# First attention stage: two heads' scores moved into the third projection step, output projection entered by groups of heads

**Profiler page.** One profiled execution on the slowest core, in us unless ns is written; L12 is line 12 of the kernel. 1 busy time (PEld: TensorE's weight loads), 2 busy tenths in 40 slices (PEclk: granted clock), 3 DMA queues, 4 the chain that ended last, 5 costly groups with the idle time before them and its releaser, 6 DMA issues.

```text
span 1089.9 us, 16320 instructions
## 1 busy us (share of the span) xinstructions
PE 1035.1 (95%) x6217; PEld 847.1 (78%) x6217; DVE 780.1 (72%) x1023; ACT 506.3 (46%) x645; POOL 111.9 (10%) x137
## 2 busy tenths in 40 slices
PE   6998999999989999698999999999999989999998
PEld 5887777878867888587778888877878877888886
DVE  5776767786666878887898787788846786454554
ACT  5536364444544584453344343335547735443441
POOL 1000000000001000581300000000850200000000
PEclk9999999999999999899999999999999999999999
DMA  8975358698726977004399898954413064655641
GB/s 314 337 277 203 116 191 323 241 371 297 256 86 216 343 262 246 17 2 162 103 328 342 294 309 284 322 200 151 135 52 135 2 193 141 207 160 188 212 152 58
DMA packets 126959, 224.12 MB, mean 206 GB/s; under 512 B 4824, under 2 KB 58296, under 8 KB 126904
## 3 DMA queue, kind: packets, MB, share of 16 engines
q1 hardware_dynamic: 125936, 220.90, 58.0%
q0 software_dynamic: 656, 2.36, 0.8%
q10 hardware_dynamic: 312, 0.10, 0.0%
HBM read 222.30 MB, written 1.05 MB: 205 GB/s over the span
## 4 chain that ended last, share of the span: by engine, by line
PE 80%; DVE 13%; issue 3%; ACT 3%; DMA 1%; SPq 0%; POOL 0%; DVEq 0%; ACTq 0%; PEldq 0%
PE psum L1732 76%; DVE adaacc L1133 3%; DVE wlo L1107 2%; DVE arena L1174 2%; ACT whi L706 2%; PE psum L2372 1%; PE psum L2202 1%; DVE arena L1220 1%; DMA raw<-in_attn_w_qkv 1%; DVE arena L1435 1%; DVE gain_b L1435 1%; PE psum L2061 1%; DVE adaw L1382 1%; DVE res L1225 0%; PE psum L2289 0%
## 5 line engine op out<-in xcount | busy, mean ns | idle before, releaser
L1107 DVE TENSOR_TENSOR wlo<-raw,whi 128x2048 fp32r<-128x2048 f32 (+1 forms) x166 | 330.5, 2006 | 132.1 <-ACT whi L706 132.0
L1732 PE MATMUL psum<-whi,xhi 128*128 128x512 f32 x880 | 350.5, 398 | 11.3 <-DVE xlo L1182 10.4
L706 ACT CAST whi<-raw 128x2048 fp32r<-128x2048 f32 (+1 forms) x166 | 278.2, 1684 | 165.4 <-PE psum L1732 141.3
L1732 PE MATMUL psum<-whi,xlo 128*128 128x512 f32 x880 | 343.9, 391 | 0.0
L1732 PE MATMUL psum<-wlo,xhi 128*128 128x512 f32 x880 | 342.2, 390 | 0.0
L1732 PEld LDWEIGHTS psum<-whi,xhi 128*128 128x128 f32 x880 | 165.8, 188 | 47.8 <-issue 14.2
L1732 PEld LDWEIGHTS psum<-whi,xlo 128*128 128x128 f32 x880 | 165.6, 188 | 35.4
L1732 PEld LDWEIGHTS psum<-wlo,xhi 128*128 128x128 f32 x880 | 166.0, 189 | 32.3
L1133 DVE SCALAR_TENSOR_TENSOR adaacc<-adaw,cact,adaacc 128x512 f32<-128x512 f32 x196 | 147.3, 752 | 7.0 <-DMA adaw<-in_ada_w 0.2
L1732 PE MATMUL psum<-whi,hhi 128*128 128x512 f32 x304 | 120.2, 395 | 4.2 <-DVE wlo L1107 2.7
L1732 PE MATMUL psum<-whi,hlo 128*128 128x512 f32 x304 | 118.5, 390 | 0.0
(11 more groups left out here) (278 smaller groups left out, 1013.6 us busy)
## 6 DMA issues: line engine op xcount, KB each, us to landing
adaw<-in_ada_w SPq DMA_DIRECT2D x48, 1024.0 KB, 5.6
raw<-in_ffn_w_in SPq DMA_DIRECT2D x88, 512.0 KB
raw<-in_ffn_w_out SPq DMA_DIRECT2D x44, 512.0 KB
raw<-in_w_up SPq DMA_DIRECT2D x16, 1024.0 KB
raw<-in_w_down SPq DMA_DIRECT2D x16, 1024.0 KB
raw<-in_hgrn_w_in SPq DMA_DIRECT2D x16, 1024.0 KB
raw<-in_attn_w_qkv SPq DMA_DIRECT2D x12, 1024.0 KB
adaw<-in_kv_ada_w SPq DMA_DIRECT2D x8, 1024.0 KB, 6.8
```

What stands on the lines that cost most here:

```text
L706: sc.copy(whi[:, s, 0:width], raw[:, s, 0:width]).then_inc(hi_ready[s], 1)
L1107: ve.tensor_tensor(wlo[:, s, 0:width], raw[:, s, 0:width], whi[:, s, 0:width].bitcast(F32), ALU.subtract).then_inc(lo_ready[s], 1)
L1732: return te.matmul(dst, lhsT, rhs, start=start, stop=stop, skip_group_check=open_)
```

**Timings so far.**

| | before |
|---|---|
| median of 3 runs | 1095.07 us (1093.2 to 1097.18) |
| the profiled execution: time, span | 1091.74 us, 1089.9 us |
| TensorE matmul busy | 1035.1 us (95%) |
| TensorE weight load busy | 847.1 us (78%) |
| VectorE busy | 780.1 us (72%) |
| ScalarE busy | 506.3 us (46%) |
| mean granted TensorE clock | 0.992 |
| chain that ended last, by engine | PE 80%, DVE 13%, issue 3%, ACT 3%, DMA 1% |

**Reference program.**

```python
u = rms_norm(h, norm_mix_pre)
q, k, v = split(u @ w_qkv, 3)                      # (256, 1024) each, 8 heads of 128
s = (q * 128 ** -0.5) @ k.T - slope[h] * (t - s_)  # causal, slope[h] = 2 ** -(h + 1)
p = softmax(s)
o = p @ v                                          # heads side by side
h = h + rms_norm(o @ w_o, norm_mix_post)
# then squared-relu MLP, and a second block (HGRN2 mixer, NSA mixer, SwiGLU MLPs)
# whose modulation vectors are silu(c) @ ada_w, independent of x
```

**Change tried.** TensorE turns heads 0 and 1 of q and k between the halves of the third projection step (into banks 4 and 5) and computes the scores of head 0 (bank 6) between the two slots of its second half. ScalarE scales both heads after the first evacuation of that step and exponentiates head 0 before the last one; VectorE takes the maxima of head 0 after its low part of slot 0. The pipeline of heads starts at step 2. At its end TensorE turns groups 0 and 1 of `ob1` inside the last two steps, and groups 2 and 3 inside `accumulate`, through `late`, before each of the two parts of slot 1; VectorE's four low parts of the groups (`turn_low`) are placed around the scaling of head 7 and the low part of slot 3.

```diff
@@ ScalarE
-            with act.Fori(0, N_QKV) as t:
+            with act.Fori(0, N_QKV - 1) as t:
                 for p in range(2):
                     split(2 * p, t + 1)
+                    evac_scaled(t, p)
                     split(2 * p + 1, t + 1)
-            for h in range(H1 + 1):
+            t = N_QKV - 1
+            split(0, t + 1)
+            evac_scaled(t, 0)
+            qk_scale(0, 4)
+            qk_scale(1, 5)
+            split(1, t + 1)
+            split(2, t + 1)
+            head_exps(0, 6)
+            evac_scaled(t, 1)
+            split(3, t + 1)
+            for h in range(2, H1 + 1):
                 if h < H1:
...
+                    qk_scale(h, h % 2)
+                head_exps(h - 1, 2 + (h - 1) % 2)
             turn(0)
@@ VectorE, last projection step
                     ada(t, 0)
                     ada(t, 1)
                     split(0, t + 1)
+                    head_maxima(0, 6)
@@ VectorE, heads
-            for h in range(H1 + 3):
...
+            for h in range(2, H1 + 3):
+                if h <= H1:
+                    head_maxima(h - 1, 2 + (h - 1) % 2)
...
+                if h == H1 + 2:
+                    turn_low(0, 0)
                 if 3 <= h:
...
-            turn(0)
+            turn_low(0, 1)
             split(3, Q_WO)
+            turn_low(0, 2)
+            turn_low(0, 3)
             ada(A_WO, 0)
             ada(A_WO, 1)
@@ TensorE
                             project_part(n, p, half, i, width)
+                        if p == 1 and half == 0 and last is not None:
+                            last()
...
+            def first_heads():
+
+                ada(A_QKV + N_QKV - 2)
+                pe.wait_ge(evac_a, 4)
+                pe.wait_ge(evac_d, 4)
+                qk_turn(0, 4)
+                qk_turn(1, 5)
+
+            def first_scores():
+
+                pe.wait_ge(bias_ready, 1)
+                head_scores(0, 6)
+
+            project(1 + Q_QKV, 2, between=lambda: ada(A_QKV))
+            project(2 + Q_QKV, 4, between=first_heads, last=first_scores)
             ada(A_QKV + N_QKV - 1)
...
-            for h in range(H1 + 3):
+            for h in range(2, H1 + 3):
...
+                if h > H1:
+                    b = h - H1 - 1
+                    pe.wait_ge(a_pts, H1 - 1 + b)
+                    turn_part(b, ob1)
+
+            def late_heads(b):
+
+                pe.wait_ge(a_os, H1 - 3 + b)
+                turn_part(b, ob1)
-            pe.wait_ge(a_os, H1)
-            turn(0, ob1)
-            accumulate(Q_WO, 0, A_WO, next_norm=1)
+            accumulate(Q_WO, 0, A_WO, late=late_heads, next_norm=1)
```

More of the change, by code:

```diff
@@ L778, in _, with evac_scaled, qk_scale @@
             act.wait_ge(bias_ready, 1)
-            with act.Fori(0, N_QKV) as t:
+            def evac_scaled(t, p):
+                act.wait_ge(used[2 * p + 1], t + (Q_QKV + 1))
+                act.wait_ge(n_rstd, 1)
+                sc.mul(qkv[:, 0, bass.ds(t * 1024 + p * 512, 512)], psum[:, 2 * p, :], rstd[:, 0:1]).then_inc(evac_a, 1)
+            def qk_scale(h, bank):
+                act.wait_ge(a_qk, h + 1)
+                if h >= 2:
+                    act.wait_ge(a_s, h - 1)
+                sc.mul(qkT[:, h % 2, 0:T], psum[:, bank, 0:T], DH1 ** -0.5)
+                sc.copy(qkT[:, h % 2, T:2 * T], psum[:, bank, T:2 * T]).then_inc(a_qks, 1)
@@ new lines, in head_exps @@
+            def head_exps(g, bank):
+                act.wait_ge(a_m, g + 1)
+                if g >= 2:
+                    act.wait_ge(a_pts, g - 1)
+                m = st1[:, g % 2, :]
+                sc.activation(pb1[:, g % 2, 0:P], psum[:, bank, 0:P], ACT.Exp, bias=m[:, 0:1], accum_out=m[:, 2:3])
+                sc.activation(pb1[:, g % 2, P:384], psum[:, bank, P:384], ACT.Exp, bias=m[:, 1:2],
+                              accum_out=m[:, 3:4]).then_inc(a_e, 1)
+            with act.Fori(0, N_QKV - 1) as t:
@@ L780, in _ @@
                 for p in range(2):
                     split(2 * p, t + 1)
-                    act.wait_ge(used[2 * p + 1], t + (Q_QKV + 1))
-                    act.wait_ge(n_rstd, 1)
-                    sc.mul(qkv[:, 0, bass.ds(t * 1024 + p * 512, 512)], psum[:, 2 * p, :], rstd[:, 0:1]).then_inc(evac_a, 1)
+                    evac_scaled(t, p)
                     split(2 * p + 1, t + 1)
-            for h in range(H1 + 1):
-                if h < H1:
[L790 to L803, removed]
@@ L1286, in qkv_step, with head_maxima @@
                     split(3, t + 1)
+            def head_maxima(g, bank):
+                m = st1[:, g % 2, :]
+                v.wait_ge(a_s, g + 1)
+                if g >= 2:
+                    v.wait_ge(a_e, g - 1)
+                ve.tensor_reduce(m[:, 0:1], psum[:, bank, 0:P], AX, ALU.max, negate=True)
+                ve.tensor_reduce(m[:, 1:2], psum[:, bank, P:384], AX, ALU.max, negate=True).then_inc(a_m, 1)
             qkv_step(0, True)
@@ L1775, in item_ready, with project @@
                 pe.wait_ge(lo_ready[s], n + 1)
-            def project(n, g, width=512, fresh=None, between=None):
+            def project(n, g, width=512, fresh=None, between=None, last=None):
                 for p in range(2):
@@ L1927, in _, with qk_turn @@
             pe.wait_ge(pool_set, 1)
-            with pe.Fori(1, N_QKV) as t:
-                project(t + Q_QKV, 2 * t, between=lambda: ada(t + (A_QKV - 1)))
+            def qk_turn(h, bank):
+                for j in range(2):
+                    for i in range(TT):
+                        ins = te.transpose(psum[:, bank, j * T + i * P:j * T + (i + 1) * P],
+                                           qkv[:, i, j * D + h * DH1:j * D + (h + 1) * DH1], ident)
+                ins.then_inc(a_qk, 1)
@@ new lines, in head_scores @@
+            def head_scores(g, bank):
+                pe.wait_ge(a_qks, g + 1)
+                x = qkT[:, g % 2, :]
+                mm(psum[:, bank, 0:384], slopeb[:, g, :], distb, True, False, True)
+                mm(psum[:, bank, 0:P], x[:, 0:P], x[:, T:T + P], False, False, True)
+                mm(psum[:, bank, P:384], x[:, P:T], x[:, T:2 * T], False, True, True).then_inc(a_s, 1)
+            def first_heads():
[4 more added lines that the diff above has]
+                qk_turn(1, 5)
@@ L1930, in _ @@
+            def first_scores():
[3 more added lines that the diff above has]
+            project(2 + Q_QKV, 4, between=first_heads, last=first_scores)
             ada(A_QKV + N_QKV - 1)
-            pe.wait_ge(bias_ready, 1)
             pe.wait_ge(evac_a, G_HIN)
             pe.wait_ge(evac_d, G_HIN)
-            for h in range(H1 + 3):
+            for h in range(2, H1 + 3):
                 if h < H1:
[L1938 to L1945, removed]
+                    pe.wait_ge(a_qks, h - 1)
+                    qk_turn(h, h % 2)
+                if h <= H1:
@@ L1946, in _ @@
                     g = h - 1
-                    pe.wait_ge(a_qks, g + 1)
                     if g >= 2:
                         pe.wait_ge(a_e, g - 1)
[L1950 to L1953, removed]
@@ L1954, in _ @@
-                if 2 <= h <= H1 + 1:
+                    head_scores(g, 2 + g % 2)
+                if h <= H1 + 1:
                     g = h - 2
@@ L1958, in _ @@
                         pe.wait_ge(a_pts, g - 1)
+                    else:
+                        pe.wait_ge(a_qks, g + 1)
                     for b in range(3):
@@ L1966, in _ @@
                         pe.wait_ge(a_os, g - 1)
+                    elif g == 1:
+                        pe.wait_ge(ada_saved, A_QKV + N_QKV)
                     o = psum[:, 6 + g % 2, :]
```

**Predicted.** The prediction took TensorE to bound this stretch, with its waits for VectorE deciding. From 1095.1 us it added a 3.6 us net shift (5.5 - 1.9) and 1.0 us of clock: 1099.7 us, 1095.0 to 1103.0 in 8 of 10 cases.

**Outcome.** The kernel now needs 0.54% more time.

The changed kernel took 1100.13 us, the median of 12 runs (1098.14 to 1104.52), beside 1094.58 us for the kernel before on the same chips (12 runs, 1092.41 to 1097.18). The ratio is 1.0054, with a 95% interval of 1.0039 to 1.0069: slower by about 5.5 us. The profiled execution took 1099.4 us with a span of 1097.5 us, TensorE's mean granted clock 0.988. The trace of the kernel before is of an execution of 1091.74 us, faster than any of its 12 runs, so the two traces lie further apart (7.6 us) than the two medians (5.5 us).

What follows compares the result with a forecast made beforehand.

Steps and rivals of the forecast that it cites:

- Entry: Start of the heads: 1.8 us of work moved out, but VectorE's two low parts hold head 1's maxima; no gain expected.
- Exit: End of the heads: with two groups turned early, the output projection starts 1.9 us earlier.
- The new wait: Output projection, between slots 1 and 2: TensorE waits about 4.6 us; modulation sum at +16.6 us, before at +11.1.
- net shift: Modulation sum in the output projection: 5.5 - 1.9 = 3.6 us later.
- The clock: Behind the modulation wait: 1.0 us added for products at 0.50 of full speed, as seen after a 5.0 us wait elsewhere.
- Everything behind hangs on TensorE: After the output projection's wait: the shift stays to the end, giving 1095.1 + 3.6 + 1.0 = 1099.7 us.
- The way that was named to the other side: VectorE's entry delay hidden, modulation wait absorbed downstream: 1095.1 - 3.7 = 1091.4 us; faster by over 0.3%: 0.07.

**Why the prediction was right, and where a term was off.**

The change costs 5.5 us (1100.13 us against 1094.58, ratio 1.0054, 1.0039 to 1.0069); 1099.7 us was predicted. The main cause is VectorE's order behind the last head. VectorE forms a piece of the second block's modulation vector there (8 passes, 6.0 us), which TensorE sums in the middle of the output projection. The piece stands behind the low parts of all four turned groups of heads, and the change turns the fourth group only after three quarters of the products that come ahead of the sum. TensorE then idles 4.72 us and finds a lower clock behind it. With the piece done in the gaps between those low parts and nothing else altered, the wait was 0 and the kernel took 1094.72 us, within error of the kernel before (ratio 0.9993, 0.9980 to 1.0005, to runs beside it with a median of 1095.79). With this end of the change alone it took 1099.46 us (1.0042), with the start alone (two heads turned and one scored in the third projection step) 1095.47 us (1.0004).

**Entry: no gain.** The prediction let the heads start no earlier, because VectorE writes two low parts of 2.28 us after the last evacuation and only then takes the maxima of head 1. The trace of the changed kernel shows that: the turning of head 1's weights came 0.2 us earlier, and TensorE's moved work turned into a wait of 2.61 us. With one of the two low parts left out, on top of the start alone, the wait fell to 0.4 us and the kernel took 1091.57 us (0.9969) instead of 1095.47 (1.0004). The Trainium skill, in "PSUM — Partial Sum Buffer", section "Engine vs sequencer instructions", says that the queues of ScalarE and VectorE are strictly first in, first out. The trace agrees: the scores of head 1 had been written by 88.3 us, and the maxima waited for their turn until 91.18. What the prediction left out is that VectorE did not hold this point before. There it had waited 1.36 us for head 1's scores, with TensorE's clock at 0.50 from 87 to 90 us. The change took away this wait and, ahead of it, the 0.6 us for the maxima of head 0, and it moved the last evacuation back by 1.8 us through the longer third step. That these came out 0.2 us apart is a balance of sizes which the prediction did not work out; to that extent its zero was luck.

**Exit: forecast 1.9 us earlier.** The first products of the output projection came 3.15 us after the turning of head 7's weights (105.50 to 108.65) instead of 4.98 (105.05 to 110.03), 1.8 us earlier.

**The new wait: 4.6 us.** The sum was forecast 16.6 us after the projection's start, by adding products, turns, the high and the low part and the piece (the terms as given make 16.5); it came after 16.84. The wait was 4.72 us, and the net shift 3.8 us for 3.6 forecast.

**The clock: 1.0 us.** This is the term that was mis-sized. Behind the wait the clock stood at 0.50 for a time and cost 1.6 us in the changed kernel's trace and 2.8 us with the end alone. With the wait filled with products that nobody reads, the one trace of that kernel shows no loss there (10.31 us from the sum to the next norm, 11.84 and 13.03 with the wait), though six runs of it don't tell its time from the changed kernel's. It was also too narrow a term, because the forecast gave a clock cost to the long wait only. The entry's new 2.6 us wait occurs in four traces; it cost nothing in the changed kernel's own, and 1.7 us in the other three (the modulation piece between the turns, the start alone, and the changed kernel with the late wait filled). The MLP's old 2.2 us wait cost 1.6 us in the changed kernel's trace and nothing in the one before. The Trainium skill, in "TensorE: Matmul & The Clock Gate", section "What's actually happening", describes a gate with two states, half rate and full, set by how busy TensorE has recently been. The windows that lie wholly in one state agree (0.50 or 1.00). An equal wait is no promise of an equal cost, though, as these traces show.

**Everything behind hangs on TensorE.** It did: the distance between the traces was 6.0 us at the next norm, and the same at the next modulation sum. The further 1.6 us of the profiled execution come from the MLP's wait. The medians differ by 5.5 us, and the net shift and the clock behind the wait (3.8 + 1.6) make 5.4. That it fits so well leans on the 1.6 of a single trace; with the 2.8 of the end alone the sum would be 6.6.

The way that was named to the other side, a faster kernel with both delays hidden or absorbed downstream, did not occur. What it needed at the entry, VectorE out of the way, is what the run without the low part showed.

**What to carry to other kernels.**

When a step is spread out on one engine (here four turns, two of them late), follow what stands behind its consumers in the program order of the next engine: a piece of work with its own deadline belongs ahead of whatever now arrives late, or in the gaps between. Work moved off TensorE's end is worth only what the next engine in the chain is ready to take up, so price the start from VectorE's queue, not from the products that have moved. Give a new TensorE wait a clock term that is a range and no fixed sum: here 0 to 1.7 us behind 2.6 us of idle time, and 1.6 to 2.8 behind 4.7. And when a step is forecast to start no earlier, ask what holds it now as well as what will hold it then.

**What the runs showed of the hardware.**

The clock does not have to fall while TensorE idles. In the changed kernel it was 1.00 in the empty window from 122 to 124 us and 0.50 from 126 to 128, when products ran again; in the kernel before, during a 5.0 us wait elsewhere, it was already 0.50 in the empty window from 440 to 442 us. In these traces a wait costs by the part of the low stretch that falls on products: 1.6 us in the changed kernel (0.50 from 126 to 129 us), 2.8 with the end alone (0.50 from 125 to 131).

A short wait can stand ahead of the lower clock too. In the kernel before and with the end alone TensorE waited 1.2 us for the scaling of head 0, and the clock was 0.50 from 87 to 90 us. The five kernels with the moved heads lack this wait, and their clock was 1.00 from 84 to 90.

The same wait has different outcomes from kernel to kernel. The 2.2 us wait in the MLP was followed by full clock in the traces of the kernel before, of the end alone and of the start less a low part. In those of the changed kernel, of the start alone and of the piece between the turns 1.6 us were lost, and 3.2 us with the late wait filled. With one trace for each kernel, whether this follows from the kernel or differs from execution to execution isn't told apart. The kernel before spreads from 1092.4 to 1097.2 us over 12 runs, which is as wide as three such losses.
